# Convolution of C moved between the X tiles, and attention and residual rows passed on by half, in an eight-core decoder layer

## What was changed

The C tiles leave the sequence of tiles: their first tap goes on ScalarE behind tiles 13, 15, 17 and 19, their other taps on VectorE there too, and one tanh and one product for all four behind tile 21. The sample's B and C rows use aux banks 0 and 2, and wait for one weighted tile fewer. VectorE forms the sample's activations, and the low half of the merged rows, ahead of a weight's low part. The attention's heads are evacuated two at a time; the first half is turned ahead of the fourth head, the second behind the first unit of the output projection. That projection's last two units run by bank of columns, so that the first half of the residual rows is turned ahead of its last products; the second half is turned behind the first unit of the up projection. The filling products there are gone.

```diff
+CONVOLVED = tuple(range(T_B, T_C)) + tuple(range(T_X, TILES))
+C_FRONT = {13: 0, 15: 1, 17: 2, 19: 3}
+C_LAST = 21
...
+def front_no(t):
+    return turn_index(t) + 1 + sum(at < t for at in C_FRONT)
+def c_front_no(i):
+    at = next(at for at in C_FRONT if C_FRONT[at] == i)
+    return front_no(at) + 1
+def tanh_no(t):
+    return turn_index(t) + 1 + (t >= C_LAST)
...
                     pe.wait_ge(smp_bc, 1)
-                    pe.wait_ge(act_ready, TILES)
+                    pe.wait_ge(xdd_ready, XT)
+                    pe.wait_ge(act_ready, tanh_no(TILES - 1))
                     for i in range(GROUPS):
...
                 pe.wait_ge(smp_act, 1)
-                pe.wait_ge(xdd_ready, XT)
+                pe.wait_ge(xdd_ready, XT - 1)
+                pe.wait_ge(cs_exp, 1)
                 for j in range(2 * GROUPS):
-                    last = nc.tensor.matmul(aux[:, j // 4, j % 4 * P:(j % 4 + 1) * P],
+                    last = nc.tensor.matmul(aux[:, j // 4 * 2, j % 4 * P:(j % 4 + 1) * P],
                                             acts_s[:, XT + j:XT + j + 1].to_broadcast([P, P]), ident, start=True, stop=True)
...
+            def turn_half(src, n, b, signal):
+                for k in range(4 * b, 4 * b + 4):
+                    last = nc.tensor.transpose(aux[:, 2 * n + b, k % 4 * R:(k % 4 + 1) * R], src[:, k * P:(k + 1) * P],
+                                               ident[0:R, 0:R])
+                last.then_inc(signal, 1)
+            def attended(h):
+                parts = [(p, v, j) for j in range(2) for p, v in ((pt_p, v_tok), (pt_s, vs_tok))]
+                for n, (p, v, j) in enumerate(parts):
+                    last = nc.tensor.matmul(pairs[k_pair][0:R, h // 2, h % 2 * XD:(h % 2 + 1) * XD], p[:, 2 * h + j, :],
+                                            v[:, j, h * XD:(h + 1) * XD], start=(n == 0), stop=(n == 3))
+                if h % 2:
+                    last.then_inc(pv_mm, 1)
+            def last_two(u0, act, name, between_halves):
+                k_pair, _ = pair_of(name)
+                hi, lo = act
+                for h in range(2):
+                    for v in range(2):
+                        u = u0 + v
+                        if h == 0:
+                            wait_parts(pe, u)
+                        for i in range(2):
+                            k = KT - 4 + 2 * v + i
+                            cols = slice(i * D + h * 512, i * D + (h + 1) * 512)
+                            for n, (x, w) in enumerate(((hi, w_hi[:, u % HRING, :]), (hi, lo_slots[slot_of(u)]), (lo, w_hi[:, u % HRING, :]))):
+                                ins = nc.tensor.matmul(pairs[k_pair][0:R, h, :], x[:, k, :], w[:, cols], start=False,
+                                                       stop=(v == 1 and i == 1 and n == 2))
+                        if h == 0 and v == 1:
+                            ins.then_inc(half_done, 1)
+                        if h == 1:
+                            ins.then_inc(step_done, 1)
+                            if v == 0:
+                                between_halves()
...
             pe.wait_ge(pair_free[k_pair], freed)
-            for h in range(XH):
-                parts = [(p, v, j) for j in range(2) for p, v in ((pt_p, v_tok), (pt_s, vs_tok))]
-                for n, (p, v, j) in enumerate(parts):
-                    last = nc.tensor.matmul(pairs[k_pair][0:R, h // 2, h % 2 * XD:(h % 2 + 1) * XD], p[:, 2 * h + j, :],
-                                            v[:, j, h * XD:(h + 1) * XD], start=(n == 0), stop=(n == 3))
-            last.then_inc(pv_mm, 1)
-            keep_warm(3, 1)
+            attended(0)
+            attended(1)
+            attended(2)
             pe.wait_ge(o_ready, 1)
-            turn_rows(o_rows, 0, o_mm)
-            keep_warm(3, 1)
-            job(U_XO, act_parts[0], "xo", halves_ready=(o_lo, 1))
-            keep_warm(1, 1)
-            pe.wait_ge(x_res, 2)
-            turn_rows(x_own, 1, x_mm)
-            keep_warm(1, 2)
+            turn_half(o_rows, 0, 0, o_mm)
+            attended(3)
+            pe.wait_ge(o_lo, 1)
+            stream(U_XO, act_parts[0], (0, 1), "xo", True, False)
+            pe.wait_ge(o_ready, 2)
+            turn_half(o_rows, 0, 1, o_mm)
+            stream(U_XO + 1, act_parts[0], (2, 3), "xo", False, False)
+            pe.wait_ge(o_lo, 2)
+            def first_half_of_x():
+                pe.wait_ge(x_res, 2)
+                turn_half(x_own, 1, 0, x_mm)
+            def after_up(u):
+                if u == U_UP:
+                    pe.wait_ge(x_res, 3)
+                    turn_half(x_own, 1, 1, x_mm)
+            last_two(U_XO + 2, act_parts[0], "xo", first_half_of_x)
...
             for j in range(4):
-                job(U_UP + 4 * j, act_parts[1], f"up{j}", after=lambda u, j=j: turn_f(j - 1) if j and u == U_UP + 4 * j + 1 else None,
+                job(U_UP + 4 * j, act_parts[1], f"up{j}",
+                    after=after_up if j == 0 else lambda u, j=j: turn_f(j - 1) if u == U_UP + 4 * j + 1 else None,
                     halves_ready=(x_lo, 3) if j == 0 else None)
...
-            for t in range(TILES):
+            for t in CONVOLVED:
                 if t == T_C - 1:
                     store_turned(0)
-                if t == T_C:
+                if t == T_X:
                     dt_step(5)
-                if t == T_C + 2:
-                    store_turned(1)
-                if t == T_X + 1:
+                if t == T_X + 3:
                     store_turned(3)
                 conv_front(t)
-                if t == T_X:
+                if t == T_X + 1:
+                    store_turned(1)
+                if t == T_X + 2:
                     store_turned(2)
+                if t in C_FRONT:
+                    c_front(C_FRONT[t])
+                if t == C_LAST:
+                    c_tanh_all()
                 lagging(t)
...
-                for b in range(2):
+                for b in range(n, 2):
                     act.wait_ge(x_gained, 2 * n + b + 1)
...
                 nc.scalar.activation(four(act_parts[0][0], b), turned_four(0, b), ACT.Copy).then_inc(o_hi, 1)
-            for u in range(U_XO, U_UP):
+                if b == 0:
+                    split_hi(act, U_XO + AHEAD)
+            for u in range(U_XO + 1, U_UP):
                 split_hi(act, u + AHEAD)
...
+            def c_taps_of(i):
+                f = tile_channel(T_C + i)
+                h = c_ch[:, i, :]
+                dve.wait_ge(tap0, c_front_no(i))
+                for k in range(1, TAPS):
+                    w = C_CW + CT * k + f
+                    ins = nc.vector.scalar_tensor_tensor(out=h, in0=cbufc[:, i, k:k + OWN], scalar=params[:, w:w + 1], in1=h,
+                                                         op0=ALU.mult, op1=ALU.add)
+                    if k < TAPS - 1:
+                        chain(ins)
+                ins.then_inc(taps, 1)
+            def c_act():
+                dve.wait_ge(tanh_done, tanh_no(C_LAST) - 1)
+                nc.vector.scalar_tensor_tensor(out=c_ch[:], in0=cbufc[:, :, 0:OWN], scalar=1.0, in1=c_ch[:],
+                                               op0=ALU.add, op1=ALU.mult).then_inc(act_ready, 1)
...
             def lagging(t):
-                if 1 <= t <= TILES:
+                if t == T_X:
+                    conv_act(T_C - 1)
+                elif 1 <= t <= TILES:
                     conv_act(t - 1)
...
-            for t in range(TILES):
+            for t in CONVOLVED:
                 if t == T_C - 1:
...
                     conv_evacuate(t)
-                if t == T_C:
+                if t == T_X:
                     dt_step(5)
...
                     split_lo(nc.vector, 3)
-                if t == T_C:
+                if t == T_X:
                     c_evacuate()
...
                 conv_taps(t)
+                if t in C_FRONT:
+                    c_taps_of(C_FRONT[t])
+                if t == C_LAST:
+                    c_act()
                 if t in SPLIT_LO:
...
                     own_rows(3)
-                split_lo(nc.vector, u + AHEAD)
                 if n == 2:
...
                     nc.vector.tensor_tensor(xdt_s[:], acts_s[:, 0:XT], smp_hp[:, 0, :], ALU.mult).then_inc(smp_act, 1)
+                split_lo(nc.vector, u + AHEAD)
                 if n in (4, 8):
                     z_gate(n // 4 - 1)
-                if u - 3 in OWN_W:
+                if u - 3 in OWN_W[0:3]:
                     own_finish(OWN_W.index(u - 3))
+                if u - 4 == OWN_W[3]:
+                    own_finish(3)
                 if u in STATE_AT:
...
             split_lo(nc.vector, U_V[0] - 1 + AHEAD)
-            split_lo(nc.vector, U_V[0] + AHEAD)
             for b in range(2):
...
                                                in1=four(act_parts[0][0], b).bitcast(F32), op0=ALU.mult, op1=ALU.subtract).then_inc(m_lo, 1)
+            split_lo(nc.vector, U_V[0] + AHEAD)
```

(99 more changed lines are left out.)

## What the kernel has to compute

```python
u = rmsnorm(x, norm_mix); z, xbc, dt, pu, ga, gb = split(u @ w_in)
act = silu(conv4(xbc))              # channels of X (2048), B (512), C (512)
xs, Bm, Cm = split(act)
ya = ssd(xs, dt, A, Bm, Cm)         # recurrence over 512 tokens, end state
yb = pool_branch(pu)
merged = sigmoid(ga) * (ya @ w_ssd_proj) + sigmoid(gb) * yb
x = x + merged @ w_o
q = rmsnorm(x, norm_x) @ w_xq
o = softmax(q @ mem_k.T / 16) @ mem_v   # 4 heads of 256
x = x + o @ w_xo
h = rmsnorm(x, norm_mlp) @ w_up
x = x + relu(h)**2 @ w_down
y = rmsnorm(x, norm_final)
```

## The kernel as it stood

| | before |
|---|---|
| PE busy, share of span | 468.0 us, 96% |
| DVE busy | 380.1 us, 78% |
| ACT busy | 297.2 us, 61% |
| mean granted TensorE clock, 60 to 80 us | 0.83 |
| mean granted TensorE clock, 80 to 380 us | 1.00 |
| DVE work on the C tiles | 62.6 to 69.5 us |
| DVE busy, 80 to 160 us | 62.3 us |
| high part of a unit (ACT) / low part (DVE) | 1.92 / 2.29 us |
| twelve products of a unit of 66 rows | 2.79 us |
| eight transposes of 66 rows | 0.55 us |
| turn of x_own begins; high parts of its two halves (ACT) | 387.28; 388.25 to 389.01 us |
| square, table load and root of the norm behind it (ACT) | 390.72 to 393.37 us |
| DMA engines busy, 400 to 440 us | 1.00 |

### Profiler output for the unedited kernel

One profiled execution on the slowest core, in us unless ns is written; L12 is line 12 of the kernel. 1 busy time (PEld: TensorE's weight loads), 2 busy tenths in 40 slices (PEclk: granted clock), 3 DMA queues, 4 the chain that ended last, 5 costly groups with the idle time before them and its releaser, 6 DMA issues.

```text
span 487.7 us, 6900 instructions; the slowest of 8 cores (484.1 to 487.7 us)
## 1 busy us (share of the span) xinstructions
PE 468.0 (96%) x2828; PEld 349.0 (72%) x2828; DVE 380.1 (78%) x402; ACT 297.2 (61%) x365; POOL 29.2 (6%) x46
## 2 busy tenths in 40 slices
PE   6999998999999999999999999999999999999994
PEld 6998998997989855555569975766875555555552
DVE  1989979888686875899999587877533688999884
ACT  3936554666454596467665766566632687777761
POOL 0100000000000215210030000200000000000000
PEclk9799997999999999999999999999999999999999
DMA  8953320221222276988789899999949999999900
GB/s 223 326 200 124 137 87 14 90 85 78 87 87 88 86 252 219 306 286 283 268 274 305 305 297 327 340 323 361 334 151 367 292 333 343 345 347 346 344 3 22
DMA packets 15815, 110.79 MB, mean 227 GB/s; under 512 B 1853, under 2 KB 1869, under 8 KB 2855
## 3 DMA queue, kind: packets, MB, share of 16 engines
q1 hardware_dynamic: 13901, 100.04, 60.8%
q0 software_dynamic: 1584, 9.51, 5.6%
q10 hardware_dynamic: 298, 0.79, 0.5%
HBM read 105.39 MB, written 4.95 MB: 226 GB/s over the span
## 4 chain that ended last, share of the span: by engine, by line
PE 65%; DVE 24%; ACT 5%; issue 3%; DMA 2%; DVEq 0%; SPq 0%; ACTq 0%
PE pair L790 30%; PE pair L686 15%; DVE w_lo L438 10%; PE pair L931 5%; DVE hbuf L1396 3%; ACT w_hi L423 2%; PE pair L946 2%; PE pair L645 2%; PE aux L715 2%; DMA w_raw<-in_weights 2%; PE pair L1019 1%; PE aux L1003 1%; DVE s_state L1531 1%; PE aux L704 1%; PE aux L973 1%
## 5 line engine op out<-in xcount | busy, mean ns | idle before, releaser
L438 DVE TENSOR_TENSOR w_lo<-w_raw,w_hi 128x2048 fp32r<-128x2048 f32 x69 | 157.2, 2290 | 25.8 <-ACT w_hi L423 25.1
L423 ACT ACTIVATE w_hi<-w_raw 128x2048 fp32r<-128x2048 f32 x69 | 131.8, 1913 | 35.9 <-PE pair L790 26.5
L438 DVE TENSOR_TENSOR more_lo<-more_raw,w_hi 128x2048 fp32r<-128x2048 f32 x23 | 52.6, 2292 | 13.1 <-ACT w_hi L423 12.6
L686 PE MATMUL pair<-u_hi,w_hi 128*128 128x258 f32 x272 | 57.0, 292 | 2.9 <-DVEq L1387 2.5
L686 PE MATMUL pair<-u_hi,w_lo 128*128 128x258 f32 x272 | 55.5, 286 | 0.0
L686 PE MATMUL pair<-u_lo,w_hi 128*128 128x258 f32 x272 | 55.4, 286 | 0.0
L423 ACT ACTIVATE w_hi<-more_raw 128x2048 fp32r<-128x2048 f32 x23 | 44.1, 1917 | 15.7 <-PE pair L790 15.4
L1396 DVE SCALAR_TENSOR_TENSOR hbuf<-cbuf,opening,hbuf 128x512 f32<-128x512 f32 x60 | 45.0, 750 | 2.5 <-ACT hbuf L1089 0.6
L686 PEld LDWEIGHTS pair<-u_hi,w_hi 128*128 128x128 f32 x272 | 42.8, 193 | 5.2 <-DVEq L1387 2.8
L686 PEld LDWEIGHTS pair<-u_hi,w_lo 128*128 128x128 f32 x272 | 42.9, 193 | 0.0
L686 PEld LDWEIGHTS pair<-u_lo,w_hi 128*128 128x128 f32 x272 | 42.9, 193 | 0.0
(11 more groups left out here) (321 smaller groups left out, 892.0 us busy)
## 6 DMA issues: line engine op xcount, KB each, us to landing
w_raw<-in_weights SPq DMA_DIRECT2D x70, 1024.0 KB, 9.7
more_raw<-in_weights SPq DMA_DIRECT2D x23, 1024.0 KB, 10.7
opening<-in_opening SPq DMA_DIRECT2D x2, 774.0 KB, 12.9
s_state<-in_state POOLq DMA_DIRECT2D x1, 1024.0 KB, 6.5
mem_raw<-in_mem_t POOLq DMA_DIRECT2D x1, 1024.0 KB, 7.7
out_state_new<-s_state POOLq DMA_DIRECT2D x1, 1024.0 KB, 8.2
out_state_end<-s POOLq DMA_DIRECT2D x1, 1024.0 KB, 10.7
ks_t<-in_keys_t POOLq DMA_DIRECT2D x1, 1024.0 KB, 9.8
```

The costliest lines, as they stand in the source:

```text
L423: nc.scalar.activation(w_hi[:, u % HRING, :], raw_slots[slot_of(u)], ACT.Copy).then_inc(hi_ready, 1)
L438: eng.tensor_tensor(lo_slots[slot_of(u)], raw_slots[slot_of(u)], w_hi[:, u % HRING, :].bitcast(F32), ALU.subtract).then_inc(lo_p if u in L ...
L686: last = nc.tensor.matmul(tile_sums(t)[:, h, 0:HALF], w, act[:, k, h * HALF:(h + 1) * HALF], start=(k == 0 and n == 0), stop=(k == KT - 1 ...
```

## Expected

The prediction took TensorE to bound the kernel, busy for 468.0 of 487.7 us. Its terms, 4.5 + 1.6 + 1.1 = 7.2 us, taken from 489.5 gave 482.3 us, between 479.2 and 486.3.

## On the chip

The kernel now needs 1.2% less time.

The changed kernel takes 482.76 us (median of four runs, 482.54 to 485.20) against 489.35 (median of four runs of the kernel before). The ratio of the means is 0.988, with a 95% interval of 0.984 to 0.992, so the kernel is faster by 1.2%: 6.5 us by the medians, 5.9 us by the means.

What follows compares the result with a forecast made beforehand.

Steps and rivals of the forecast that it cites:

- The front: Among the X tiles: with C behind tiles 13 to 19, evacuation precedes TensorE's need; about 4.5 of 4.7 us won.
- The slow tile behind it: Tile behind the evacuation wait: 7.91 us against 5.77 for a later one, since it began at the lower clock.
- The sample's rows no longer wait for the last weighted tile: At the sample's rows: TensorE's wait for the last weighted tile goes, winning 1.6 of 1.8 us.
- The merged rows' low half is formed ahead of a weight's low part: At the merged rows: their low half comes ahead of a low part, winning 1.1 of 1.2 us.
- Attention output and output projection: Passing rows by half: attention output wins 2.7 us, filling behind the output projection goes, stalls eat it; together 0.
- The two stalls: In the up projection: late weight parts delay the third and fourth units, some 2.5 and 1.7 us.

## Review

### Why the prediction was right on the time, and which of its steps missed

**Main cause.** The kernel went from 489.24 to 482.76 us by the medians, 6.5 us less, and more than half of that comes from one move: VectorE no longer convolves C before it evacuates the pair that TensorE needs among the X tiles. With the C tiles alone put back into the sequence the kernel took 486.55 us, so the move is worth 3.3 to 3.8 us. From the begin of the decay sums to the end of the tile behind them TensorE took 14.4 us before and 10.4 after, in the median of the cores.

**The front was sized too high, and this is the step that failed: 4.5 us expected.** The wait of 2.5 us for the evacuation went entirely, as forecast. The slow tile behind it did not become fast on every core: the prediction took its slowness for a consequence of the wait alone. In the changed kernel four of eight cores still fall to the lower clock, with TensorE busy throughout, and their tile takes 6.9 to 7.4 us; on the other four it takes 5.9. From the sums' begin to the tile's end the fallen cores won about 3.2 us against the median before (14.4 to 11.2), the others 4.8 (to 9.7). The wait did have a part in it: before, the mean clock from 68 to 82 us was 0.63 to 0.76 on all eight cores, on the fallen cores of the changed kernel it is 0.88, and with C put back into the sequence, and the wait with it, it is 0.63 to 0.76 on all eight again. The term was also a little too large from the start: 7.91 us counts the tile from its first product and 5.77 the later ones from the end of the product before; counted alike, a tile at full clock takes 6.02 us, so there were 4.4 us to win, and not 4.7.

What the rest of the fall follows is the stretch of small decay products, 32 columns each: with four full products of 256 columns put among them no core fell in the profiled execution, the tile took 5.9 us everywhere, and the kernel took 483.09 us in its single run. The Trainium skill, in "TensorE: Matmul & The Clock Gate", Part 1 on the HAM clock gate, puts it so: "the default state is throttled, and activity releases the throttle". The trace agrees that the clock follows what TensorE does; and it shows the clock falling on a TensorE that the profile counts as busy for 14.00 of 14.00 us.

**The sample's rows no longer wait for the last weighted tile, 1.6 us expected.** Right: the wait of 1.8 us is gone, and the stretch that holds it went from 102.6 to 100.6 us.

**The merged rows' low half is formed ahead of a weight's low part, 1.1 us expected.** The wait of 1.2 us is gone, and the stretch went from 54.4 to 53.3 us in the median, but it took 53.0 to 54.2 by core. On two of the four slowest cores a wait of 0.7 to 1.1 us for the residual rows behind that projection took part of it back. The trace shows what stood before it: on the core that waited 1.1 us ScalarE had been idle 1.42 us for the transfer of a unit, VectorE's low part of that unit ran from 318.55 to 320.84 us, and VectorE began the residual rows only as it ended, at 320.76. On a core without that wait the low part was through at 318.48. No run tested this.

**Attention output and output projection, 0 expected together.** Right in its mechanism, a little too low in its size. The attention output won 2.9 us (9.9 to 7.0) and the output projection another 1.7 by TensorE's times (14.62 to 12.95 up to the up projection's first product), and the up projection gave most of it back, so that the whole stretch went from 41.7 to 41.2 us. The two stalls forecast at 2.5 and 1.7 us measured 2.1 and 1.4. They come from program order: the third unit's rounding stood behind rows that TensorE turns only after the first unit, and the fourth behind the norm. With the unit roundings on ScalarE put ahead of these, and one low part on VectorE ahead of the norm to match, the stalls were 0.7 and 0 us and the kernel took 480.57 us. With the rows passed on whole again, as before the change, it took 484.25 us, and that stretch 41.7. One piece of the delay is the root's table load, 1.28 us in the trace. The Trainium skill's page "ScalarE: Activation LUTs", under "What ACT_TABLE_LOAD costs", states about 1283 ns for the load and about 1380 ns for a drain with it: the first agrees, and of the second this trace shows nothing, since the root began 0.01 us behind the load.

**The sum.** The forecast of 482.3 us was met within 0.5, and part of that is luck, since errors offset each other: the front brought 1.3 us less than forecast on half of the cores, three of the four slowest among them, while the sample's stretch and the passing by halves brought some 0.4 and 0.5 us more.

### What to carry to other kernels

Work that an in-order engine does ahead of freeing a buffer costs the consumer its wait, and moving that work to a stretch with idle time wins it; a slow stretch behind the wait belongs to the gain only if nothing else lowers the clock there, so look what TensorE did before it, core by core. Where rows are passed on by half to hide a turn, check what else stands behind the later half in each engine's program: here two weight roundings did, and two stalls of 3.5 us together took most of a gain of 4.6 until the roundings were put first.

### What was not expected of the hardware

The granted clock fell, with TensorE counted as busy for all of the 14.00 us from 68 to 82 us, in four of eight cores of the same program, and the four others, with the same instructions, kept 1.00. Which cores fall is not fixed: in the changed kernel it was 1, 3, 4 and 5, with the rows passed on whole 0, 1, 3, 4, 6 and 7. Nor is the depth of the fall: with the weight roundings put first, one core had 0.76 in those 14 us with no wait in them, as low as most cores before the change. And all eight cores, with TensorE busy for all of the stretch from 80 to 160 us, were granted the full clock (1.00) there in the traces of both kernels.
